# Four more projection steps beside the last heads of layer 0, with three of sixteen expert rows per head added by VectorE

**Trace summary.** One profiled execution on the slowest core, in us unless ns is written; L12 is line 12 of the kernel. 1 busy time (PEld: TensorE's weight loads), 2 busy tenths in 40 slices (PEclk: granted clock), 3 DMA queues, 4 the chain that ended last, 5 costly groups with the idle time before them and its releaser, 6 DMA issues. The chain is left out here.

```text
span 3916.5 us, 36810 instructions
## 1 busy us (share of the span) xinstructions
PE 3426.9 (87%) x9512; PEld 1672.7 (43%) x9512; DVE 2693.2 (69%) x6307; ACT 1655.9 (42%) x4806; POOL 1457.0 (37%) x1321
## 2 busy tenths in 40 slices
PE   8988888888998989999999899898888888888887
PEld 4433433334444444455545474343333333333332
DVE  5767766768989977555555478566777777767765
ACT  3134444445555544533334315334445444444443
POOL 0044444444544434444444200033444434443442
PEclk9999999999999999999999999899999999999999
DMA  7389999999999999999999860269999999999997
GB/s 308 140 352 419 420 420 410 420 420 398 416 399 403 415 419 417 408 420 420 420 419 419 353 231 22 86 258 401 420 420 416 420 415 413 406 420 417 408 416 332
DMA packets 202771, 1462.16 MB, mean 373 GB/s; under 512 B 23104, under 2 KB 23488, under 8 KB 27328
## 3 DMA queue, kind: packets, MB, share of 16 engines
q0 software_dynamic: 189648, 1375.82, 85.5%
q1 hardware_dynamic: 12912, 84.00, 5.5%
HBM read 1457.63 MB, written 2.10 MB: 373 GB/s over the span
## 5 line engine op out<-in xcount | busy, mean ns | idle before, releaser
L1383 PE MATMUL ps<-arena 128*128 128x512 f32 x5120 | 2424.6, 613 | 422.0 <-ACT arena L1428 419.1
L1542 POOL DMA_INDIRECT arena<-experts,arena x1280 | 1437.1, 1123 | 2039.4 <-PE ps L1383 1815.7
L1461 DVE CUSTOM_DVE_ANT_0 arena<-arena 128x1024 f32<-128x1024 f32 x1280 | 1559.3, 1225 | 868.3 <-DMA arena<-experts,arena 859.5
L1383 PEld LDWEIGHTS ps<-arena 128*128 128x128 f32 x5120 | 930.8, 192 | 1735.9 <-ACT arena L1428 870.3
L1420 ACT ACTIVATE arena<-arena 128x1 f32<-128x1 f32 x1280 | 258.4, 202 | 1554.1 <-DVE arena L1461 1543.7
L1428 ACT ACTIVATE arena<-arena 128x128 f32<-128x128 f32 x1280 | 514.7, 402 | 104.8 <-PE ps L1383 15.1
L1424 ACT ACTIVATE arena<-arena 128x1 f32<-128x1 f32 x1280 | 378.0, 295 | 91.2 <-issue 3.8
L1178 PE MATMUL ps<-arena 128*128 128x256 f32 x1280 | 289.6, 379 | 2.2 <-ACT arena L1328 2.2
L1178 PEld LDWEIGHTS ps<-arena 128*128 128x128 f32 x1280 | 241.9, 190 | 62.1 <-issue 30.5
L702 PE MATMUL ps<-arena 128*128 128x256 f32 x1024 | 233.6, 382 | 3.2 <-PEq L1548 3.2
L702 PEld LDWEIGHTS ps<-arena 128*128 128x128 f32 x1024 | 195.8, 192 | 50.8 <-issue 26.6
(11 more groups left out here) (176 smaller groups left out, 2044.3 us busy)
## 6 DMA issues: line engine op xcount, KB each, us to landing
arena<-diff_w_in SPq DMA_DIRECT2D x24, 1024.0 KB, 9.1
arena<-experts,arena POOLq DMA_INDIRECT x1280
arena<-w_mod SPq DMA_DIRECT2D x16, 1024.0 KB, 5.0
arena<-w_late POOLq DMA_DIRECT2D x16, 1024.0 KB, 5.3
arena<-peer_wq SPq DMA_DIRECT2D x12, 1024.0 KB, 9.5
arena<-w_mod SPq DMA_DIRECT2D x4, 2048.0 KB, 18.0
arena<-w_early SPq DMA_DIRECT2D x8, 1024.0 KB, 9.1
arena<-b_mod POOLq DMA_DIRECT2D x12, 512.0 KB, 10.2
```

What stands on the lines that cost most here:

```text
L1383: last = nc.tensor.matmul(acc(t)[:, half * 512:(half + 1) * 512], diag[:, n % DIAGS, :], ring[:, n % SLOTS, D + half * 512:D + (half + 1) ...
L1461: nc.vector.tensor_tensor_reduce(out=u_row, in0=u_row, in1=h_of(t), scale=1.0, scalar=0.0, op0=ALU.mult, op1=ALU.add, accum_out=dots[:, j: ...
L1542: nc.gpsimd.indirect_dma_start(out=ring[:, n % SLOTS, :], out_offset=None, in_=experts, in_offset=bass.IndirectOffsetOnAxis(ap=idx_sb[:, u ...
```

**Old kernel.**

| | before |
|---|---|
| median of three runs | 3923.26 us |
| profiled execution | 3918.29 us, span 3916.5 us |
| PE busy | 3426.9 us (87%) |
| VectorE busy | 2693.2 us (69%) |
| ScalarE busy | 1655.9 us (42%) |
| GpSimd busy | 1457.0 us (37%) |
| HBM read | 1457.63 MB, mean 373 GB/s |

**Task.**

```python
def diff_attention_mixer(hc, hl, w_in, lam, sub_g, w_out, depth_idx, ctx_out):
    ...
        q, k, v = jnp.split(h @ w_in, 3, axis=-1)
    ...
    ql, kl = apply_axial_rope(ql, cos, sin), apply_axial_rope(kl, cos, sin)
    ...

def peer_ffn(h, w_q, keys, u, v):
    # h [T, D]; u, v [N_EXPERTS, D]; 8 heads, the 16 best experts of each
    ...
    def block(args):
        hb, eb, gb = args
        act = jax.nn.gelu(jnp.einsum('tkd,td->tk', u[eb], hb), approximate=False)
        return jnp.einsum('tk,tkd->td', (gb * act).astype(hb.dtype), v[eb])
```

**Modification.** In units 42 to 47 (tile 5) the rows 4, 8 and 13 of each head are weighted and added by VectorE to a sum in SBUF instead of by PE, 18 rows in all; ScalarE makes no diagonal for them, and the sum of VectorE joins that of PE when the tile ends. The value steps of tile 2 (four chunks) move from layer 1 to layer 0, so 44 steps stand there: units 46 and 47 have four places for a step instead of three. In layer 1 the chunks of keys and values alternate, and the late accumulations are shared out among the steps by weight, five to a value step and three to another. The first token transposes of tile 2 move from unit 44 to unit 42. Some buffers have other places, and two semaphores of table loads become one. Hunks of addresses and of the renamed semaphores are left out here.

```diff
@@ -240,7 +241,8 @@
 
     def late_share(s):
 
-        return 48 * max(0, min(s - 1, 22)) // 22
+        done = [5 if c >= 8 else 3 for c, _ in STEPS[N_FIRST + 2:]]
+        return 48 * sum(done[:max(0, s - 1)]) // sum(done)
 
     def late_ready(j):
 
@@ -571,12 +577,14 @@
     a_cols_ps = bank(4, 32)
     rope_sb = at(A_ROPE_AT, LT, 2, 64)
     FIRST = ORDER[:4]
-    STEPS = ([(c, t) for c in range(12) for t in (FIRST[2:] if c < 4 else FIRST)]
-             + [(0, 2), (1, 2), (2, 2), (0, 3), (1, 3), (2, 3)] + [(c, t) for c in range(3, 12) for t in ORDER[4:]])
-    N_FIRST = 40
+    RING_CHUNKS = [3, 4, 8, 5, 9, 6, 10, 7, 11]
+    STEPS = ([(c, t) for c in range(12) for t in (FIRST[2:] if c < 4 else FIRST if c < 8 else FIRST + [2])]
+             + [(0, 2), (1, 2), (2, 2), (0, 3), (1, 3), (2, 3)]
+             + [(c, t) for c in RING_CHUNKS for t in (ORDER[4:] if c < 8 else ORDER[5:])])
+    N_FIRST = 44
     PRODUCTS = 8
     SIDE = 31
-    LATER = 44
+    LATER = 42
 
     def a_weights(load):
         return at(A_W_AT[load % 2], 2048)
@@ -684,8 +692,12 @@
 
     def step_product(pe, i):
         c, t = STEPS[i]
-        if i in (0, N_FIRST, N_FIRST + 3):
-            pe.wait_ge(sem("a_tr_out"), {0: 4, N_FIRST: 5, N_FIRST + 3: 6}[i])
+        if i == 0:
+            pe.wait_ge(sem("a_tr_out"), 4)
+        if i == STEPS.index((8, 2)):
+            pe.wait_ge(sem("a_tr_out"), 5)
+        if i == STEPS.index((0, 3)):
+            pe.wait_ge(sem("a_tr_out"), 6)
         if i < N_FIRST or c < 2:
             load = c + (0 if i < N_FIRST else 12)
             pe.wait_ge(sem(f"a_w{load % 2}"), 16 * (load // 2 + 1))
@@ -753,7 +766,14 @@
 
     xn_ps = PS[:, 4 * 512:4 * 512 + D]
     xn_first = at(PHT_AT, D)
-    PLACES_PE, PLACES = (2, 7, 12), (3, 5, 7)
+
+    def places(u):
+
+        return ((2, 7, 12), (3, 5, 7)) if u < 46 else ((1, 5, 9, 12), (2, 4, 6, 7))
+
+    def step_at(u, n):
+
+        return sum(len(places(v)[0]) for v in range(SIDE + 3, u)) + n
 
     def beside_pe(pe, u, j):
         if u in (SIDE, SIDE + 1) and j in (2, 5, 8, 11):
@@ -1156,6 +1174,42 @@
 
         OUT_HALVES = {(0, 4): (2, 0), (0, 11): (2, 1), (1, 3): (3, 0), (1, 8): (3, 1)}
 
+        def added(n):
+
+            u, j = n // TOPK, n % TOPK
+            return layer == 0 and u >= 42 and j in (4, 8, 13)
+
+        ADDED = [0]
+        for n in range(slots):
+            ADDED.append(ADDED[-1] + added(n))
+
+        def placed(n):
+
+            return n - ADDED[n]
+
+        def sum_of(t):
+
+            return at(7168, D)
+
+        def slot_free(pool, n):
+            if n >= 0 and added(n):
+                W(pool, "rows_added", ADDED[n] + 1)
+            elif n >= 0:
+                W(pool, "slots_free", placed(n) + 1)
+
+        def add_row(dve, n):
+
+            j = n % TOPK
+            a, row = sum_of(n // TOPK // PEER_HEADS), ring[:, n % SLOTS, D:2 * D]
+            W(dve, "weights", ADDED[n] + 1)
+            if ADDED[n] == ADDED[n // TOPK // PEER_HEADS * PEER_HEADS * TOPK]:
+                last = nc.vector.tensor_scalar(a, row, act_out[:, j:j + 1], None, ALU.mult)
+            else:
+                last = nc.vector.scalar_tensor_tensor(out=a, in0=row, scalar=act_out[:, j:j + 1], in1=a,
+                                                      op0=ALU.mult, op1=ALU.add)
+            last.then_inc(S("rows_added"), 1)
+            dve.drain()
+
         def paired(r):
 
             return layer == 0 and r >= SINGLE + 2
@@ -1330,7 +1384,12 @@
         def finish_tile(dve, t):
 
             W(dve, "acc", t + 1)
-            nc.vector.tensor_tensor(h_of(t), acc(t), mod_of(t, 2), ALU.mult).then_inc(S("acc_free"), 1)
+            if ADDED[(t + 1) * PEER_HEADS * TOPK] > ADDED[t * PEER_HEADS * TOPK]:
+                nc.vector.tensor_tensor(sum_of(t), sum_of(t), acc(t), ALU.add).then_inc(S("acc_free"), 1)
+                dve.drain()
+                nc.vector.tensor_tensor(h_of(t), sum_of(t), mod_of(t, 2), ALU.mult)
+            else:
+                nc.vector.tensor_tensor(h_of(t), acc(t), mod_of(t, 2), ALU.mult).then_inc(S("acc_free"), 1)
             dve.drain()
             nc.vector.tensor_tensor(X[:, order[t], :], X[:, order[t], :], h_of(t), ALU.add).then_inc(S("x_out"), 1)
             dve.drain()
@@ -1378,13 +1437,14 @@
             r = scored(u)
             for j in range(TOPK):
                 n = u * TOPK + j
-                W(pe, "diag", n + 1)
-                for half in range(2):
-                    last = nc.tensor.matmul(acc(t)[:, half * 512:(half + 1) * 512], diag[:, n % DIAGS, :],
-                                            ring[:, n % SLOTS, D + half * 512:D + (half + 1) * 512],
-                                            start=(head == 0 and j == 0),
-                                            stop=(head == PEER_HEADS - 1 and j == TOPK - 1), skip_group_check=True)
-                last.then_inc(S("slots_free"), 1)
+                if not added(n):
+                    W(pe, "diag", placed(n) + 1)
+                    for half in range(2):
+                        last = nc.tensor.matmul(acc(t)[:, half * 512:(half + 1) * 512], diag[:, placed(n) % DIAGS, :],
+                                                ring[:, n % SLOTS, D + half * 512:D + (half + 1) * 512],
+                                                start=(head == 0 and j == 0),
+                                                stop=(head == PEER_HEADS - 1 and j == TOPK - 1), skip_group_check=True)
+                    last.then_inc(S("slots_free"), 1)
                 if r and j == 1:
                     q_product(pe, r[0])
                 if r and j == (5 if len(r) == 1 else 4):
@@ -1421,11 +1481,14 @@
                     act.drain()
                     if j == 0:
                         W(act, "gates", u + 1)
-                    nc.scalar.activation(act_out[:, j:j + 1], act_out[:, j:j + 1], ACT.Copy,
-                                         scale=gate_sb[:, u % AHEAD_UNITS, j:j + 1])
+                    weight = nc.scalar.activation(act_out[:, j:j + 1], act_out[:, j:j + 1], ACT.Copy,
+                                                  scale=gate_sb[:, u % AHEAD_UNITS, j:j + 1])
+                    if added(n):
+                        weight.then_inc(S("weights"), 1)
+                        continue
                     act.drain()
-                    W(act, "slots_free", n - DIAGS + 1)
-                    nc.scalar.activation(diag[:, n % DIAGS, :], pid, ACT.Copy, scale=act_out[:, j:j + 1]
+                    W(act, "slots_free", placed(n) - DIAGS + 1)
+                    nc.scalar.activation(diag[:, placed(n) % DIAGS, :], pid, ACT.Copy, scale=act_out[:, j:j + 1]
                                          ).then_inc(S("diag"), 1)
                 if r and b == (2 if len(r) == 1 else 1):
                     copy_q(act, r[0])
@@ -1461,6 +1524,8 @@
                     nc.vector.tensor_tensor_reduce(out=u_row, in0=u_row, in1=h_of(t), scale=1.0, scalar=0.0,
                                                    op0=ALU.mult, op1=ALU.add, accum_out=dots[:, j:j + 1]
                                                    ).then_inc(S("dots"), 1)
+                    if j >= 2 and added(n - 2):
+                        add_row(dve, n - 2)
                 if b == 0 and len(before) == 2:
                     gates(dve, before[1])
                 if len(chosen) == 1:
@@ -1538,7 +1603,7 @@
                 u, j = n // TOPK, n % TOPK
                 if j == 0:
                     W(pool, "idx", u + 1)
-                W(pool, "slots_free", n - SLOTS + 1)
+                slot_free(pool, n - SLOTS)
                 nc.gpsimd.indirect_dma_start(
                     out=ring[:, n % SLOTS, :], out_offset=None, in_=experts,
                     in_offset=bass.IndirectOffsetOnAxis(ap=idx_sb[:, u % AHEAD_UNITS, j:j + 1], axis=0)
...
```

More of the change, by code:

```diff
@@ L69 @@
 A_V_AT = 24296
+A_V2_AT = 5120
 A_QT_AT = 30440
 A_HT_AT = 32488
-A_HT2_AT = 5120
+A_HT2_AT = 49896
 A_W2_AT = 34536
@@ L81 @@
 A_INTO_AT = 4096
-A_FROM_AT = 4160
-A_ROOT_AT = 5184
+A_FROM_AT = 48872
+A_ROOT_AT = 4160
 A_LAM_AT = 17280
@@ L565, in build, with v_of @@
     KT = at(A_KT_AT, NT, HEADS, P)
-    V = at(A_V_AT, NT, D)
+    def v_of(t):
+        return at(A_V2_AT if t == 2 else A_V_AT + D * t, D)
     QT = at(A_QT_AT, LT, HEADS, P)
@@ L585, in m_weights, with a_ring_weights @@
         return at(WQ_AT + 2048 * (c % 6), 2048)
-    def a_ring_weights(c):
-        return at(RING_AT + 2048 * ((c - 3) % 6), 2048)
+    def a_ring_weights(e):
+        return at(RING_AT + 2048 * (e % 6), 2048)
     def a_row(c):
@@ L604, in beside_sp @@
     def beside_sp(sp):
-        sp.dma_start(a_cols, cols[1]).then_inc(sem("a_cols_in"), 16)
+        sp.dma_start(a_cols, cols[1]).then_inc(sem("a_tables_in"), 16)
         for c in range(PRODUCTS):
@@ L609, in beside_sp @@
                 if c == 5:
-                    sp.dma_start(at(A_ROPE_AT, LT * 128), rope).then_inc(sem("rope_in"), 16)
```

(26 more changed lines are left out.)

**Forecast.** Gathers (DMA) were taken to bound layer 0's last heads and PE the start of layer 1. Four steps -10, two loads -5 and the extra pass +1.3 gave -13.7 us, about 3910 us, range 3902 to 3919.

**Outcome.** New time over old: 0.9967, so close to no change.

The changed kernel takes 3908.86 us (median of eight runs, 3907.89 to 3912.97) against 3924.52 us of the kernel before in the same comparison (eight runs, 3916.4 to 3927.45). The ratio is 0.9967, 95% interval 0.9958 to 0.9976, so 9 to 16 us are gained. The profiled execution took 3911.92 us, its span is 3910.1 us. The profiled execution of before (3918.29 us) was one of the shorter ones, so the two traces differ by less than the medians do.

A forecast was written before the change was run, and what follows sets the result against it.

The forecast's parts named there:

- The gathers bound the end of layer 0: Last heads of layer 0: DMA at 1.01 of capacity bounds; 18 row additions, 22 us over six units, fit VectorE's idle half.
- the strongest way to a slower time: VectorE's additions wait for ScalarE's weights, delay dots and starve DMA: 22 us or more, about 3932 us; slower chance 0.06.
- The two loads cost about 5 us in the last unit: End of layer 0: two 1 MB weight loads delay gathered rows; issued about 20 us later, most of 5 us is saved.
- Four steps are 14.6 us of PE, of which 10 are credited: Start of layer 1, bound by PE: four of 24 steps leave, 3.66 us each; 10 us credited of 14.6.
- Both limits that the forecast had named: Start of layer 1: VectorE's 42 accumulations, 31.5 us, and DMA's late weights come close to limiting; hence 10 us credited.
- The extra pass costs 1.3 us: End of the tile in layer 0: one more VectorE pass on the path, 1.3 us with its drain.
- The additions make room for the four steps: Last heads of layer 0: work leaving PE shortens nothing by itself but makes room for the four moved steps.

**Why the prediction was right, and which terms were off.**

The main cause: four of 24 projection steps left a stage that PE bounds, the opening of layer 1, which went from 100.26 to 92.91 us (-7.35), and the two weight loads that follow the last step of layer 0 no longer stand among the last gathers (-5.26). An extra pass at the tile's end gives 1.83 back. These sum to -10.8 us; the measured ratio, 0.9967, stands for 9 to 16 us, and 3908.86 us lie next to the 3910 that were forecast. That they lie so close is in part luck: the forecast's terms gave 13.7 us, the traces give 10.8 for the same terms, and the medians differ by 15.7, in a kernel before whose eight runs went from 3916.4 to 3927.45 us.

- **The gathers bound the end of layer 0, so PE's relief is worth nothing by itself and VectorE has time for the additions.** Right. With the additions alone put into the kernel before, the last product of layer 0 came 253.55 us after the start of unit 42 (the first head of the last tile), exactly as before, and the kernel took 3924.37 against 3923.41 us. So the strongest way to a slower time, additions that hold up the products, did not come about either.
- **The two loads cost about 5 us in the last unit, and most of it is saved.** Right: all of it was saved, 5.26 us. The loads were issued 27 us later, counted from the start of unit 42, and not 20, and so behind the last product. Holding back these loads alone in the kernel before, with no step moved, took it from 3923.41 to 3918.06 us and the last product from 253.55 to 248.29 us, the changed kernel's own figure. Behind the loads two products in the kernel before stood 4.98 us apart instead of 2.49 (2206.60 to 2211.58 us), as if the loads had half of the transfers. The Trainium skill, "DMA: Bandwidth & Descriptors", section "Queues, rings and completion order", says that a DMA engine takes turns between the queues that have work for it; this trace agrees, with that doubled spacing.
- **Four steps are 14.6 us of PE, of which 10 are credited.** The direction and the reasons for the discount were right, the size was off: 7.35 us were gained. This is the mis-sized term. VectorE's late accumulations stayed at 31.5 us, and PE waited for VectorE 9.6 us in the stage instead of 3.7; 1.0 us more went into the last matmul between the steps and the scores, which took 2.08 us instead of 1.12. Both limits that the forecast had named have a part in the waits. Ahead of 3.38 us of them VectorE itself had waited 5.91 us for late weights, with the DMA engines at 1.05 of their capacity from 2264 to 2268 us; ahead of the other 6.2 us it was at work on accumulations. With each accumulation cut to 8 of its 512 columns, and the same weights loaded, the stage took 85.60 us, 7.3 less than in the changed kernel, and PE's three waits fell to 2.3 us; VectorE still waited 4.79 us for the late weights. So by these waits VectorE's work was the larger limit and the transfer the smaller.
- **The extra pass costs 1.3 us.** Too small: from the last product to the first step of layer 1 it is 9.34 us instead of 7.51, and 9.46 with the additions alone, so 1.8 to 1.95. The pass itself is the 1.3 us forecast (the first two of the tile's passes start at 2231.67 and 2232.99 us). The other half microsecond stands ahead of it: from the last product to the first pass, which waits for PE, it is 4.96 us instead of 4.43. In the changed kernel's trace the last moved step, 3.62 us on PE, starts at 2224.54 us and the last product at 2226.71, so PE comes late to the last two rows and takes them one behind the other. With the additions alone no step stands there, but PE had idled 7.36 and 2.80 us, the clock was at 0.79 in the stretch from 2228 to 2236 us, and the last two rows took 5.12 us instead of 3.60.
- **The additions make room for the four steps.** Right in direction, but less room was needed than that makes one think. With PE adding all rows and the four steps still moved, the kernel took 3915.35 us, and PE was only 2.6 us late at the end of layer 0: rows that follow each other took it 1.76 us each, and it was busy 78.9 of the last 80 us before the last product, which came no later.

Two things stay open. The kernel without the additions is 6.5 us slower than the changed one by the medians, with overlapping intervals; the traces locate 4.2 of them, of which 0.8 have a shown cause. And attention, the same code before and after, took 246.65 us in the profile before and 250.42 after, with 250.84 in two other runs of the older step order. The mean granted clock was 0.90, 0.88 and 0.89 there, so the lower clock goes with the longer time, but that the change lowers it is not shown.

The alternation of values and keys is a small part: with plain order and even shares the stage took 94.62 us, 1.7 more, and the kernel 3911.76 us.

**What to carry to other kernels.**

When work is moved out of a stage that one engine bounds, look for what is next in it: here VectorE's work between the steps and the transfers that feed it stayed the same, and of 14.6 us taken from PE only 7.35 came through. A stage bound by transfers has its own prices: weight loads that nobody needs yet cost their full transfer time here (5.26 us for 2 MB) when they were issued among the last gathers; issued about 3 us ahead of the last product they delayed neither it nor the first step of layer 1. In this kernel, relief for PE beside saturated gathers was room, not time; it paid only through what was put into it.

**What the runs showed of the hardware that had not been expected.**

The distance from unit 42 to the last product repeats to within 0.3 us, 248.29 to 248.57 in six kernels and 253.55 in both with the loads early, though PE, VectorE and ScalarE did different work beside the gathers. Two loads of 1 MB moved it by 5.26 us, about the time of two rows at 2.49 us each.

At the start of attention the granted clock goes to half (1.2 of 2.4 GHz) whether PE had idled 4.48 us before or had been kept busy; with twelve extra matmuls in that gap, what the rows show before the fall is 4 us in which PE was busy 1.85 while it waited for ScalarE. How low it stayed was not the same in executions of like code: in the kernel before the mean granted clock from the first scores to layer 1's first product was 0.90 and the stretch took 246.65 us; in two others with its step order it was 0.89 and 250.84 us.
